# Order and pairing of work in the first block, the HGRN branch and the tail of a hybrid decoder step

## The edit

- Norm of block 0: ScalarE takes the sum of squares and the root of each of the four tiles in turn, in place of one root for all four, and VectorE starts on a tile when its root is there.
- HGRN branch, all blocks: the order of the projections is decays, values, queries, gates in place of decays, queries, gates, values. The weight pieces are laid out in that order. The exponents of the decays are computed beside the values; `qtT` is multiplied beside the queries; the keys are transposed between queries and gates.
- RWKV of block 0: tiles 0 and 1 go side by side, tile 1 in PSUM banks 2 and 3 (those of the chain) with its own work buffers and a third set of tile buffers. Then tiles 2 and 3 are woven with the chains of tiles 0, 1 and 2, and the chain of tile 3 stands alone.
- Tail: block 3's dense passes are woven with the sample's by a table, `TAIL_STEPS`, in place of one by one. SyncE reads the last users of a piece of the ring in both.
- The tables `SAMPLE_STEPS`, `DENSE_PARTS` and `CHAIN_STEPS` have other digits.

The core of the diff, without the other tables and the parts of VectorE and ScalarE that follow TensorE's in the same way:

```diff
-X_COLS = ((512, 512), (0, 512), (1536, 512), (1024, 512), (3584, 256), (2560, 512), (3072, 512), (2048, 512))
+X_COLS = ((512, 512), (1024, 512), (0, 512), (1536, 512), (3584, 256), (2560, 512), (3072, 512), (2048, 512))
...
-SAMPLE_STEPS = ("010020001001000104000000000100200010", "100100000202000110200010000001100101", "002100020001011100020102101012201000", "100001010101040001100020100110000000", "2001011202101030221044")
+SAMPLE_STEPS = ("000001020100000100100100001000000000", "000000000102020101110321000301100101", "100100020010021200001311002011110110", "132000200000020020012101102210101202", "2180")
...
 CHAIN_STEPS = (
-    ("1111110000100000", "2111010000010000", "1011011001000010"),
-    ("1001100100110010", "1101010200000100", "0002101011000010"),
-    ("0111000100001101", "1110010001010100", "0012110101000000"),
-    ("0010010101010110", "0102010001010100", "1110010012000000"),
+    ("111111000001100102021101010101",),
+    ("1000102000110100", "0111110100001000", "0101110011000010"),
+    ("0120000000110101", "0211000100010001", "0001121100000100"),
+    ("0001001101001110", "0111010001001001", "1010101101001000"),
 )
+TAIL_STEPS = ("012111111111110291000002010411130122", "000111000160000230000203030001231021", "0201000000500100000130051")
...
-    for _ in together(dense(g[NBLK - 1]), dense(g[SAMPLE])):
+    beside = to_end(dense(g[SAMPLE]))
+    for _ in woven(dense(g[NBLK - 1]), beside, "".join(TAIL_STEPS)):
+        pass
+    for _ in beside:
+        pass
...
+            B.tile.append(tile_buffers(A))
+            A = Arena(arx, XA, start)
+            B.LM_beside = [pairs_of(A.bf(1024)) for _ in range(2)]
+            B.R_beside = heads(A.bf(512))
...
+        def tile_set(g, i):
+            return RB[g.id].tile[0 if g.is_s else i % 3 if g.id == 0 else i % 2]
+
+        def tile_work(g, i):
+
+            B = RB[g.id]
+            if g.id == 0 and i == 1:
+                return B.LM_beside, B.R_beside, (2, 3)
+            return B.LM, B.R, (SAMPLE_BANKS if g.is_s else PROMPT_BANKS).x
+
+        def last_in_banks(g, i):
+
+            return i - 2 if g.id == 0 and i == 2 else i - 1
...
-            return (("f_mm", b, 3), ("q_mm", b, 3), ("g_mm", b, 3), ("v_mm", b, last), ("u_mm", b, 13), ("u_mm", b, 7), ("u_mm", b, 11), ("u_mm", b, 3))[p]
+            return (("f_mm", b, 3), ("v_mm", b, last), ("q_mm", b, 3), ("g_mm", b, 3), ("u_mm", b, 13), ("u_mm", b, 7), ("u_mm", b, 11), ("u_mm", b, 3))[p]
...
         def y_done(b, p):
 
-
-            if b == NBLK - 1:
-                b = SAMPLE
...
-                name, *key = y_done(*divmod(n - YSLOTS, NY))
-                e.wait_ge(*on(name, *key))
+                used, q = divmod(n - YSLOTS, NY)
+                for d in (used, SAMPLE) if used == NBLK - 1 else (used,):
+                    name, *key = y_done(d, q)
+                    e.wait_ge(*on(name, *key))
...
-            free = lambda s: ("hg_act.tf", b, s) if s < 4 else ("hg_act.qs", b, s - 4) if s < 8 else ("hg_act.gs", b, s - 8)
-            for s in range(12):
-                p, j = s // 4, s % 4
+
+            def project(name, p, s, freed_by):
+                j = s % 4
                 if j == 0:
                     e.wait_ge(*x_in(b, p))
-                if s >= 2:
-                    e.wait_ge(*on(*free(s - 2)))
+                if freed_by:
+                    e.wait_ge(*on(*freed_by))
                 w = x_piece(b, p)
                 for k in range(8):
                     m = e.matmul(pst[K.x[s % 2]][:, 0:n], w[:, k, j * 128:(j + 1) * 128], h[:, k, 0:n], start=k == 0, stop=k == 7)
-                m.then_inc(*inc(("f_mm", "q_mm", "g_mm")[p], b, j))
-                yield
-            e.wait_ge(*x_in(b, 3))
-            w = x_piece(b, 3)
+                m.then_inc(*inc(name, b, j))
+
+            for j in range(4):
+                project("f_mm", 0, j, j >= 2 and ("hg_act.tf", b, j - 2))
+                yield
+            e.wait_ge(*x_in(b, 1))
+            w = x_piece(b, 1)
             for j in range(5):
                 if j < len(T):
-                    e.wait_ge(*(on("v_tm", b, j - 2) if j >= 2 else on("hg_act.gs", b, 2 + j)))
+                    e.wait_ge(*(on("v_tm", b, j - 2) if j >= 2 else on("hg_act.tf", b, 2 + j)))
                     for k in range(8):
                         m = e.matmul(pst[K.x[j % 2]][0:r, :], h[:, k, j * 128:j * 128 + r], w[:, k, :], start=k == 0, stop=k == 7)
                     m.then_inc(*inc("v_mm", b, j))
+                yield
+            valued = (("v_tm", b, 0), ("hg_act.tf", b, 3)) if g.is_s else (("v_tm", b, len(T) - 2), ("v_tm", b, len(T) - 1))
+            for j in range(4):
+                project("q_mm", 2, j, valued[j] if j < 2 else ("hg_act.qs", b, j - 2))
                 yield
             e.wait_ge(*on("hg_dve.kt", b, 3))
...
+            for j in range(4):
+                project("g_mm", 3, j, ("hg_act.qs", b, 2 + j) if j < 2 else ("hg_act.gs", b, j - 2))
+                yield
...
-            B, T = RB[b], RB[b].tile[i % len(RB[b].tile)]
+            B, T = RB[b], tile_set(g, i)
+            LMs, R_tile, bank = tile_work(g, i)
             cc = slice(i * 128, i * 128 + g.rows)
             R0 = slice(0, g.rows)
-            X, Y_ = (pst[k] for k in banks(g).x)
-            Xb, Yb = (psb[k] for k in banks(g).x)
+            X, Y_ = (pst[k] for k in bank)
+            Xb, Yb = (psb[k] for k in bank)
             e.wait_ge(*on("keys.bt", b, 3))
-            if i:
-                e.wait_ge(*on("R", b, i - 1, g.nlev - 1))
+            if i and not (b == 0 and i == 1):
+                e.wait_ge(*on("R", b, last_in_banks(g, i), g.nlev - 1))
+            if b == 0 and i == 3:
+                e.wait_ge(*on("chain_pe.y", 1))
...
+            if b == 0 and i == 0:
+                e.wait_ge(*on("R", b, 1, g.nlev - 1))
...
         def pe_rwkv(e, g):
             yield
-            yield from pe_tile(e, g, 0)
+            if g.id:
+                yield from pe_tile(e, g, 0)
+            else:
+                yield from together(pe_tile(e, g, 0), pe_tile(e, g, 1))
+                tiles = itertools.chain(pe_tile(e, g, 2), pe_tile(e, g, 3))
+                chains = itertools.chain.from_iterable(pe_chain(e, g, i) for i in range(3))
+                yield from woven(tiles, to_end(chains), "".join(CHAIN_STEPS[0]))
+                yield from pe_chain(e, g, 3)
             if g.is_s:
                 yield from pe_sample_state(e, g)
-            else:
+            elif g.id:
...
+            def square(i):
+                e.activation(B.hb[i][0:r, :], B.xin[i][0:r, :], AF.Square, accum_out=small[0:r, c + i:c + i + 1])._wait_ge(*(on("xin_s") if g.is_s else on(f"xin{i}", b) if b else on(f"xfirst{i}"))).then_inc(*inc("nrm_act.sum", b, i))
+
+            def root(i, j):
+                rstd = small[0:r, c + nt + i:c + nt + j]
+                e.activation(rstd, small[0:r, c + i:c + j], AF.Ln, bias=NORM_EPS, scale=1.0 / D)._wait_ge(*on("nrm_act.sum", b, j - 1)).then_inc(*inc("nrm_act.ln", b, j - 1))
+                e.activation(rstd, rstd, AF.Exp, bias=0.0, scale=-0.5)._wait_ge(*on("nrm_act.ln", b, j - 1)).then_inc(*inc("rstd", b, j - 1))
+
+            def turned(i):
+                e.copy(hT_of(g)[:, :, i * 128:i * 128 + r], psb[x[i % 2]].rearrange("p (k c) -> p k c", k=8)[:, :, 0:r])._wait_ge(*on("h_tr", b, i)).then_inc(*inc("hT", b, i))
+
+            if b == 0:
+                for i in range(nt):
+                    square(i)
+                    root(i, i + 1)
+                    if i:
+                        turned(i - 1)
+                turned(nt - 1)
...
-            for s in range(12):
-                p, j = s // 4, s % 4
-                ps = pst[K.x[s % 2]][:, 0:n]
-                if p == 0:
-                    e.activation(B.tf[:, j, :], ps, AF.Tanh, bias=0.0, scale=0.5)._wait_ge(*on("f_mm", b, j)).then_inc(*inc("hg_act.tf", b, j))
-                elif p == 1:
-                    e.activation(B.qs[j], ps, AF.Silu)._wait_ge(*on("q_mm", b, j)).then_inc(*inc("hg_act.qs", b, j))
-                else:
-                    e.activation(B.gs[j], ps, AF.Silu)._wait_ge(*on("g_mm", b, j)).then_inc(*inc("hg_act.gs", b, j))
-                if j == 3 and not g.is_s:
-                    act_x(e, b, 2 + p)
+            ahead = lambda p: None if g.is_s else act_x(e, b, p)
+            for j in range(4):
+                e.activation(B.tf[:, j, :], pst[K.x[j % 2]][:, 0:n], AF.Tanh, bias=0.0, scale=0.5)._wait_ge(*on("f_mm", b, j)).then_inc(*inc("hg_act.tf", b, j))
+                if j == 3:
+                    ahead(2)
                 yield
             for j in range(5):
                 if j < len(T):
                     e.copy(B.v_tm[j][0:r, :], pst[K.x[j % 2]][0:r, :])._wait_ge(*on("v_mm", b, j)).then_inc(*inc("v_tm", b, j))
-                if j == len(T) - 1 and not g.is_s:
-                    act_x(e, b, 5)
+                if j == len(T) - 1:
+                    ahead(3)
...
```

(89 more changed lines are left out.)

6 lines of the change are left out of this document (3 added, 3 removed).

## The computation

```python
h = rmsnorm(x, norm_mix_g)
u = h @ w_in                       # [HGRN q,f,i,g | RWKV r,k,v,lora | gates]
# HGRN2, 4 heads, state 128x128, chunks of 64
b = cumsum(log(lb + (1 - lb) * sigmoid(f)));  k = (1 - lb) * sigmoid(-f);  q = silu(q)
o = (q * exp(b)) @ S + mask((q * exp(b)) @ (k * exp(-b)).T) @ i
S = S * exp(b_last) + (k * exp(b_last - b)).T @ i
o_a = rmsnorm(o) * silu(g)
# RWKV-7, 8 heads, state 64x64
sk = S @ kk
S = S * w - outer(sk, kk * a) + outer(v, k);   y = S @ r
o_b = (groupnorm(y) + bonus) * g
# merge and MLP
x = x + (sigmoid(u_ga) * (o_a @ w_a_out) + sigmoid(u_gb) * (o_b @ w_b_out)) @ w_out
x = x + square(relu(rmsnorm(x) @ w_up)) @ w_down
y = rmsnorm(x)
```

## The kernel as it stood

| what | value |
|---|---|
| median of 3 runs | 1609.2 us (1607.64 to 1628.67) |
| time of the profiled execution | 1601.22 us |
| its span on the slowest core | 1599.7 us |
| spans of the eight cores | 1574.1 to 1599.7 us |
| PE, DVE, ACT busy | 85%, 53%, 48% |
| mean granted TensorE clock, slowest core | 0.899 |
| chain that ended last, by engine | PE 71%, DVE 10%, ACT 9%, issue 6%, DMA 3% |

### Profiler output for the unedited kernel

The page is one execution under the profiler, slowest core; times in us unless marked ns, Lnnn a source line. Parts: engine busy times, 40 slices in busy tenths (PEclk is TensorE's granted clock), DMA queues, the critical chain, the costliest instruction groups (busy, mean ns, idle before and its releaser), DMA issues.

```text
span 1599.7 us, 32905 instructions; the slowest of 8 cores (1574.1 to 1599.7 us)
## 1 busy us (share of the span) xinstructions
PE 1357.5 (85%) x13094; PEld 701.6 (44%) x13094; DVE 843.1 (53%) x1513; ACT 761.3 (48%) x1404; POOL 52.4 (3%) x96
## 2 busy tenths in 40 slices
PE   3785577669879987899989989899899899988996
PEld 1332356424334444544444455444444554444452
DVE  2358855464185844445376645472867453644232
ACT  3675255343376434355576343574773444423021
POOL 1000000000000000010000000000000000100000
PEclk9886555679999998899989999999999999998998
DMA  9994960369965776256423231364222221652241
GB/s 208 176 253 77 179 184 24 78 163 203 231 183 158 181 172 168 64 174 221 145 72 118 101 107 55 138 223 137 84 96 102 81 81 41 212 173 93 81 158 59
DMA packets 69796, 218.19 MB, mean 136 GB/s; under 512 B 29136, under 2 KB 37712, under 8 KB 53136
## 3 DMA queue, kind: packets, MB, share of 16 engines
q1 hardware_dynamic: 45088, 128.16, 23.7%
q0 software_dynamic: 20528, 60.66, 19.4%
q10 hardware_dynamic: 4032, 27.26, 5.0%
HBM read 204.25 MB, written 48.47 MB: 158 GB/s over the span
## 4 chain that ended last, share of the span: by engine, by line
PE 71%; DVE 10%; ACT 9%; issue 6%; DMA 3%; SPq 0%; ACTq 0%; DVEq 0%; POOL 0%; POOLq 0%
PE ps L1255 15%; PE ps L1239 15%; PE ps L1163 7%; PE ps L783 5%; PE ps L893 5%; PE ps L1206 3%; PE ps L1217 2%; PE ps L990 2%; PE ps L966 1%; DVE sb_arx L1795 1%; PE ps L978 1%; PE ps L984 1%; DMA sb_xring<-wbfx 1%; DMA sb_yring<-wbf 1%; ACT sb_arx L1450 1%
## 5 line engine op out<-in xcount | busy, mean ns | idle before, releaser
L1239 PE MATMUL ps<-sb_hT,sb_yring 128*128 128x512 bf16 x1024 | 243.8, 386 | 0.9 <-ACT sb_hT L1585 0.9
L1255 PE MATMUL ps<-sb_yring,sb_ary 128*128 128x512 bf16 x1024 | 242.4, 388 | 0.9 <-DVE sb_arx L1795 0.7
L1591 ACT ACTIVATE sb_ary<-ps 128x512 f32<-128x512 f32 x128 | 75.8, 596 | 161.9 <-PE ps L1239 148.3
L1255 PEld LDWEIGHTS ps<-sb_yring,sb_ary 128*128 128x128 bf16 x1024 | 96.3, 99 | 119.6 <-issue 18.5
L1934 DVE TENSOR_TENSOR sb_ary<-sb_ary 128x512 bf16<-128x512 f32 x128 | 87.2, 690 | 115.9 <-ACT sb_ary L1591 115.3
L1239 PEld LDWEIGHTS ps<-sb_hT,sb_yring 128*128 128x128 bf16 x1024 | 95.0, 99 | 114.5 <-issue 15.8
L1163 PE MATMUL ps<-sb_hT,sb_yring 128*128 128x512 bf16 x512 | 122.9, 386 | 8.5 <-DMA sb_yring<-wbf 6.1
L1795 DVE TENSOR_TENSOR sb_arx<-ps,sb_arx 128x512 bf16<-128x512 f32 x80 | 55.3, 691 | 91.6 <-PE ps L990 91.1
L1908 DVE SCALAR_TENSOR_TENSOR sb_ary<-sb_ary,ps 128x512 f32<-128x512 f32 x64 | 43.5, 686 | 104.3 <-PE ps L1206 104.3
L1945 DVE TENSOR_TENSOR sb_ary<-sb_ary,ps 128x512 f32<-128x512 f32 x64 | 43.8, 687 | 103.5 <-PE ps L1255 103.5
L1450 ACT CAST sb_arx<-ps 128x512 bf16<-128x512 f32 x80 | 46.8, 585 | 108.0 <-PE ps L978 107.1
(11 more groups left out here) (406 smaller groups left out, 2369.4 us busy)
## 6 DMA issues: line engine op xcount, KB each, us to landing
sb_yring<-wbf SPq DMA_DIRECT2D x54, 1024.0 KB, 4.9
sb_xring<-wbfx ACTq DMA_DIRECT2D x24, 1024.0 KB, 5.4
sb_yring<-wy POOLq DMA_DIRECT2D x18, 1024.0 KB, 10.8
wbf<-sb_yring SPq DMA_DIRECT2D x18, 1024.0 KB, 7.1
sb_yring<-wbf SPq DMA_DIRECT2D x24, 768.0 KB, 6.9
sb_ary<-xp POOLq DMA_DIRECT2D x16, 512.0 KB, 7.0
y_p<-sb_ary POOLq DMA_DIRECT2D x16, 512.0 KB, 4.3
sb_yring<-wy POOLq DMA_DIRECT2D x8, 768.0 KB, 10.5
```

Of the source, the lines that this page charges most:

```text
L1239: m = e.matmul(p, wu[:, k, (fb % 4) * 128:(fb % 4 + 1) * 128], h[:, k, 0:n], start=k == 0, stop=k == 7)
L1255: m = e.matmul(p, M.aT[:, k, i * 128:i * 128 + r], wd[k // 8][:, k % 8, :], start=k == 0, stop=k == 15)
L1591: e.activation(M.rl[s % 2][:, 0:n], pst[next(bank)][:, 0:n], AF.Relu)._wait_ge(*on("up_mm", b, s)).then_inc(*inc("rl", b, s))
```

## Timing with the edit

The edit saved 2.3% of the run time.

The changed kernel takes 1570.4 us (median of 4 runs, 1568.3 to 1577.5). In the runs taken beside it the kernel before takes 1608.4 us (median of 4 runs, 1606.2 to 1628.7). The ratio is 0.977 with a 95% interval of 0.9744 to 0.9796: 38 us less, or 2.3%.

What follows compares the result with a forecast made beforehand. TensorE was taken to set the end in most stretches, though idle 52 us in the first block from 160 to 320 us. Terms 17 + 5 + 1 + 4 = 27 us took 1609 to 1582 us, range 1560 to 1608.

Steps and rivals of the forecast that it cites:

- The new places in later blocks count as nothing, since TensorE is nearly full there.: Blocks after the first: the changed places of steps were counted as 0 us, TensorE being nearly full there.
- The order gives the first block 5 us.: First block, HGRN branch: the decay chain can begin before queries and gates, estimated 5 us less.
- That the first block gains most: HGRN order: the first block was to gain most, since its weights still arrive; estimated 5 us.
- Pairing the tiles takes a third of 52 us, 17 us.: First block, 160 to 320 us: one tile's products fill the other's waits, removing a third of TensorE's 52 us idle.
- The norm by tile gives 1 us.: Start of the kernel: the norm touches a 24.3 us wait that is mostly loading, so 1 us less.
- The 9.6 us wait of the first tile for the last keys, which was to stay: First block: this later 9.6 us wait was forecast to stay, as its VectorE work is not cut.
- The sample's products fill the 7.1 us wait of the tail, 4 us.: Tail: the sample's products fill TensorE's 7.1 us wait for the normalised rows, 4 us less.
- The way to the slower side: Sample's state chain ends first period, dense steps wait on ring loads: 27 us lost, some 10 added, 1619; no separate chance.

## Afterwards

### Why the prediction held its range, and which terms were off

The forecast was 27 us less, 1582 us; measured were 38 us less, 1570 us, within the range of 1560 to 1608. The direction was right and the sum too small, and the outcome, just over 2% faster, was the one given 0.42 and not the one given 0.54. That the sum came this near is in part luck. Its terms were 17 us for the paired tiles, 5 for the HGRN order in the first block, 4 for the tail, 1 for the norm and 0 for blocks 1 to 3; the stretches of the profiles give 4.7, 3.3, 7.3, 0 and 18.1, and the two largest errors, 12.3 us too much for the tiles and 18.1 too little for blocks 1 to 3, go against each other.

**The main cause.** The gain comes from the HGRN order together with tables that were set for it, and neither has it alone. With the new order of projections (decays, values, queries, gates) alone the kernel took 1628.8 us against 1606.0; with the new digits of the tables that place the dense passes and chains of blocks 1 to 3 alone 1618.2; with both 1602.7 against 1609.5, and with both the stretch from block 0's merge to block 3's fell from 1011.0 to 998.2 us, where the single effects (1019.1 and 1027.1) would have added to 1035.2. In the full change that stretch is 992.9 us: 18.1 of the 33.4 us by which the median core's span fell. The other large part is of the same kind: block 0's merge starts at 361.6 us before, at 378.0 us with the order alone, at 367.3 us with the paired tiles and the sample places that go with them alone, and at 357.0 us with order, pairs and places together. The woven tail needs neither: alone it takes the tail from 219.1 to 210.1 us.

The profile shows the waits behind it. In the old order the key transposes stand right behind the last projection and wait for the decay chain of ScalarE and VectorE: 8.7 us in blocks 1 to 3 before, 22.5 us with the new digits alone, none with the new order. With the new order and the old digits, projections wait 12.9 us for ScalarE to empty their banks, and 5.2 us with the new digits. These are the slowest cores' waits. Of the 14.5 us by which TensorE's idle time in blocks 1 to 3 fell, the 8.7 us are the largest part that has a name; the rest is spread over smaller waits. In block 1 the waits of TensorE before, 400 to 475 us:

```profile
PE ps L783 <- DMA sb_xring<-wbfx: 6.4, 1, 6.4
PE ps L800 <- DVE sb_arx L1649: 4.7, 1, 4.7
PE ps L838 <- ACT sb_Shb L1359: 2.4, 2, 1.5
```

After, 395 to 460 us:

```profile
PE ps L805 <- DMA sb_xring<-wbfx: 2.6, 1, 2.6
PE ps L872 <- ACT sb_Shb L1429: 2.5, 3, 1.5
PE ps L805 <- ACT sb_arx L1392: 2.2, 1, 2.2
```

The second line of before is gone and has no heir; the wait for a weight piece is shorter as well. The granted clock from block 0's merge to block 1's RWKV projections is 0.94 before, 0.95 with the order alone, 0.97 with order and digits, 0.98 in the full change (medians of the cores), and that stretch fell from 117.0 to 106.9 us.

**"The new places in later blocks count as nothing, since TensorE is nearly full there."** This is the step that failed. From block 0's merge to block 3's TensorE was idle 88.7 us before (sum of the four stretches' medians) and 74.2 us after; its busy time, for the same products, fell by another 2.9 us. A share of 91% busy looks nearly full and still hides 89 us in small waits. The stretch gave more than any other, 18.1 us.

**"The order gives the first block 5 us."** The first RWKV projection of block 0 came 3.3 us earlier, so the size was near. The mechanism is there: before, block 0's key transposes waited 8.2 us for the decay chain, and that wait is gone. But the order doesn't give this by itself: with the order alone, and the old places of the sample's steps, that projection came 14.6 us later (108.7 us). The other places of the sample's steps are part of that term. That the first block gains most is wrong too: the same wait was 8.7 us in the later blocks, and they gave 18.1 us.

**"Pairing the tiles takes a third of 52 us, 17 us."** Mis-sized; the idle time in 160 to 320 us fell from 52 to 47 us. From the first tile to the last chain the time fell from 160.2 to 150.1 us. But the first tile now starts 67 us after the first RWKV projection and not 61, as more of the sample's products stand ahead of it (TensorE's busy time there is 46.6 us, was 41.3). From block 0's first RWKV projection to its merge it went from 267.5 to 262.8 us: 4.7 us. The term had named the reason, that part of the idle time is the sample's: of the four longest waits now, 16.9 of 24.3 us are the sample's. It gave that part too little weight. With the paired tiles and their sample places alone the first tile started 12.9 us later, the stretch behind it was 9.2 us shorter, and the kernel took 1613.7 us against 1606.0. How much is the pairing and how much the new sample places isn't told apart by any run, since the pairing needs a table of another length.

**"The norm by tile gives 1 us."** It gave nothing that can be seen: the first projection starts at 30.1 us, before at 29.8. The transposes start 12 us earlier and TensorE then waits 8.8 us for the first weights. That the start is loading was right. The 9.6 us wait of the first tile for the last keys, which was to stay, is no longer there as one wait, as more of the sample's products stand ahead of the tile, but the tile starts 2.8 us later, not earlier.

**"The sample's products fill the 7.1 us wait of the tail, 4 us."** The mechanism was right and the size too small: the wait fell to 0.7 us and the tail by 7.3 us (9.0 us with the woven tail alone). What was left out is the clock. On the slowest core before, TensorE is at half speed for 13.7 us from 1440 us on, beginning within the longest part of that wait, 5.4 us; six of the eight cores have 13.7 us of it in that place, the others 10.2 and 6.8. After, six have 3.4 us there and two 6.8 us. Of the tail's time TensorE's idle part fell from 26.5 to 21.3 us and its busy part, for the same products, from 191.9 to 189.1 us (medians of the cores).

**The way to the slower side** was that the sample's chain ends the first period and the new places only disturb, for 1619 us. It did not come about for the whole, but it is what the parts do when taken alone: against 1606.0 us before, with the pairs and their sample places alone 1613.7 us, with the digits alone 1618.2 us. Of the waits on ring loads that it named, the one in the tail fell from 3.2 to 1.2 us.

### What to carry to other kernels

A table that places one stream's steps between another's belongs to the order of the steps it was set for. Change the order and the table in one step and time them together: here each of two such parts cost 0.8% to 1.5% alone, and together they made the kernel 0.3% faster, and 2.3% with the paired tiles, their tables and the tail. When an engine is over 90% busy, add up what is left (here 89 us between the first block's merge and the fourth's) and look at which short waits recur in each block, and at the granted clock behind them, before you call it full.

### What the runs showed of the hardware

A wait can cost more than its length, when TensorE comes out of it at the lower of its two clock levels. In the tail before, a wait of 7.1 us (four parts, the longest 5.4 us) went with 13.7 us at 1.2 GHz; with the wait filled the tail was 7.3 to 9.0 us shorter, 2.9 us of it in busy time for the same products. With the new digits of blocks 1 to 3 alone, a 10.1 us wait in block 2 was followed by two 10 us windows at a mean granted clock of 0.57 and 0.77. In an engine's stream a product that is ready stands behind one that is not, even when they belong to different sequences: with the new HGRN order alone, TensorE waited 6.3 us for the input of a transpose of the sample's, and block 0's value products behind it started about 10 us after their bank was free (54.8 and 44.6 us). That is what the Trainium skill's page "PSUM — Partial Sum Buffer", section "Engine vs sequencer instructions", says of TensorE, whose products start and complete in program order; the 10 us agree with it.
